# Up projections: seven products in two of three pairs, eight half-size weight tiles, other banks for the second pair

### Which function is being tuned?

```python
def conv_glu_ffn(h, w_up, w_conv, b_conv, w_down):
    a, u = jnp.split(h @ w_up, 2, axis=-1)
    return (jax.nn.gelu(dwconv3(a, w_conv, b_conv)) * u) @ w_down

def conv_ffn(xn, w_up, conv_w, w_down):
    up = xn @ w_up
    a, g = jnp.split(up, 2, axis=-1)
    a = causal_dwconv(a, conv_w)
    return (jax.nn.silu(a) * g) @ w_down
```

### What was edited?

Of the pairs 4 to 21 two of three (W W P, six times) are now by seven products instead of one of two: twelve per layer, not nine. A weight quarter (half of a unit's tile) now has one of eight places in WH and WL, taken in turn, and waits for the quarter eight places back to be used; the making order of a seven-product pair is 22, 11, 12, s1, s2, s4, s3. The second of two neighbouring seven-product pairs keeps its products in half banks of banks 2, 3, 5 and 1 (`sums_in`), and waits for reads of the first: product 2 for `w_read`, product 5 (third in order) for the release of the first pair's second output. VectorE's order becomes a walk over the pairs, with the weight sums of pair x + 1 ahead of the outputs of pair x; of the FL parts three rather than six are made within the walk. The counter `lin_free` starts at 2.

```diff
@@ -184,11 +184,26 @@
 HALF = ("mlq", "mlk", "mlo", "mg")
 
 PAIR0 = 4
-NWINO = 9
+KINDS = "PPPPWWPWWPWWPWWPWWPWWP"
+NWINO = KINDS.count("W")
 HM = S // 2
 HK = KB // 2
 EARLY_F = 6
-assert PAIR0 + 2 * NWINO == FB
+assert len(KINDS) == FB and KINDS.endswith("WP")
+
+PARTS = {"P": ("p0", "p1", "p2", "p3"), "W": ("11", "12", "s1", "22", "s2", "s4", "s3")}
+MAKE = {"P": ("p0", "p1", "p2", "p3"), "W": ("22", "11", "12", "s1", "s2", "s4", "s3")}
+ENDS = {"p1": 1, "s4": 1, "p3": 2, "s3": 2}
+RAW_AT = {"p0": (0, 0), "p1": (0, 1), "p2": (1, 0), "p3": (1, 1), "11": (0, 0), "12": (0, 1), "22": (1, 1),
+          "s1": (1, 1), "s2": (0, 0), "s4": (0, 1), "s3": (1, 0)}
+POS, BEFORE = {}, [0]
+for _m in range(PAIR0, FB):
+    for _q in PARTS[KINDS[_m]]:
+        POS[_m, _q] = len(POS)
+    BEFORE.append(BEFORE[-1] + len(PARTS[KINDS[_m]]) - 2)
+SKIP = -len(POS) % (2 * NSLOT)
+POS = {_k: _p + SKIP for _k, _p in POS.items()}
+AT_POS = {_p: _k for _k, _p in POS.items()}
 SPL = {"x": 0, "mem": 8, "out": 16, "down0": 24, "aout": 32, "down1": 40, "bout": 48}
 NORM = {"x": 0, "mem": 1, "out": 2, "down0": 3, "aout": 4, "down1": 5, "bout": 6}
 
@@ -374,8 +389,8 @@
     oh_ready, ol_ready, bout_read = sem("oh_ready"), sem("ol_ready"), sem("bout_read")
     out_done = sem("out_done")
     xg_ready, x_diff, xd_hi, xd_lo = sem("xg_ready"), sem("x_diff"), sem("xd_hi"), sem("xd_lo")
-    w_hi, w_lo, w_sum, w_prod, w_copy = sem("w_hi"), sem("w_lo"), sem("w_sum"), sem("w_prod"), sem("w_copy")
-    half_hi, half_lo = sem("half_hi"), sem("half_lo")
+    w_hi, w_lo, w_sum, w_used, w_copy = sem("w_hi"), sem("w_lo"), sem("w_sum"), sem("w_used"), sem("w_copy")
+    w_read = sem("w_read")
 
     def col(name, n=0, rows=slice(0, P)):
 
@@ -414,13 +429,51 @@
 
         return t[:, bass.ds(n, 1), :].rearrange("p o s -> p (o s)")
 
-    def up_slots(name):
-
-        return [(U[name] + n) % NSLOT for n in range(NSLOT)]
-
     def quarter(t, s, h):
 
         return t[:, s, h * UW // 2:(h + 1) * UW // 2]
+
+    def made(of_quarter, of_unit, l, m, q, order=MAKE):
+
+        if q in ENDS:
+            return of_unit, U[f"up{l}"] + 2 * m + ENDS[q]
+        names = [n for n in order[KINDS[m]] if n not in ENDS]
+        return of_quarter, l * BEFORE[-1] + BEFORE[m - PAIR0] + names.index(q) + 1
+
+    def used(l, m, q):
+
+        return made(w_used, unit_done, l, m, q, PARTS)
+
+    def used_before(l, m, q):
+
+        p = POS[m, q] - 2 * NSLOT
+        while p >= 0 and p not in AT_POS:
+            p -= 2 * NSLOT
+        if p < 0:
+            return unit_done, U[f"up{l}"] + 2 * PAIR0 + p // 2 + 1
+        return used(l, *AT_POS[p])
+
+    def tile_at(l, m, q):
+
+        p = POS[m, q]
+        return (U[f"up{l}"] + p // 2) % NSLOT, p % 2
+
+    def raw_at(l, m, q):
+
+        j, h = RAW_AT[q]
+        return (U[f"up{l}"] + 2 * m + j) % NSLOT, h
+
+    def sums_in(l, m):
+
+        if KINDS[m - 1] != "W":
+            return WP
+        b = LB[(O[f"up{l}"] + 1) % 2]
+        return {1: b[:, 0:HM], 3: b[:, HM:S], 2: bank[2][:, 0:HM], 7: bank[2][:, HM:S], 5: bank[3][:, 0:HM],
+                6: bank[3][:, HM:S], 4: bank[5][:, 0:HM]}
+
+    def wino_index(l, m):
+
+        return NWINO * l + KINDS[:m].count("W")
 
     def f_name(p, s):
 
@@ -578,51 +631,23 @@
                 for j in range(per):
                     lo(U[name], j, i, per)
 
-        def low_quarter(s, h, s_raw, h_raw):
-
+        def low_quarter(l, m, q):
+
+            (s, h), (s_raw, h_raw) = tile_at(l, m, q), raw_at(l, m, q)
+            pool.wait_ge(*made(w_hi, hi_ready, l, m, q))
             for c in range(2):
                 w = slice(h * UW // 2 + c * 2 * P, h * UW // 2 + (c + 1) * 2 * P)
                 r = slice(h_raw * UW // 2 + c * 2 * P, h_raw * UW // 2 + (c + 1) * 2 * P)
                 last = nc.gpsimd.tensor_tensor(WL[:, s, w], RAW[:, s_raw, r], WH[:, s, w].bitcast(F32), ALU.subtract)
-            return last
+            last.then_inc(made(w_lo, lo_ready, l, m, q)[0], 1)
 
         def up_lows(name, l):
 
             for j in range(2 * PAIR0):
                 lo(U[name], j, 0, 0)
-            s0, s1, s2, s3 = up_slots(name)
-
-            def last_low(l, i):
-
-                pool.wait_ge(hi_ready, U[name] + 2 * (PAIR0 + 2 * i) + 4)
-                low_quarter(s3, 1, s3, 1).then_inc(lo_ready, 1)
-
-            for i in range(NWINO):
-                w = NWINO * l + i
-                u = U[name] + 2 * (PAIR0 + 2 * i)
-                pool.wait_ge(w_hi, 5 * w + 1)
-                low_quarter(s1, 0, s1, 1).then_inc(w_lo, 1)
-                if i:
-                    last_low(l, i - 1)
-                pool.wait_ge(w_hi, 5 * w + 2)
-                low_quarter(s0, 0, s0, 0).then_inc(w_lo, 1)
-                pool.wait_ge(w_hi, 5 * w + 3)
-                low_quarter(s0, 1, s0, 1).then_inc(w_lo, 1)
-                pool.wait_ge(w_hi, 5 * w + 4)
-                low_quarter(s1, 1, s1, 1).then_inc(w_lo, 1)
-                pool.wait_ge(w_hi, 5 * w + 5)
-                low_quarter(s2, 1, s0, 0).then_inc(w_lo, 1)
-                pool.wait_ge(half_hi, 2 * w + 1)
-                low_quarter(s2, 0, s2, 0).then_inc(half_lo, 1)
-                pool.wait_ge(hi_ready, u + 1)
-                low_quarter(s3, 0, s0, 1).then_inc(lo_ready, 1)
-                pool.wait_ge(hi_ready, u + 2)
-                low_quarter(s3, 1, s1, 0).then_inc(lo_ready, 1)
-                pool.wait_ge(hi_ready, u + 3)
-                low_quarter(s2, 1, s2, 1).then_inc(lo_ready, 1)
-                pool.wait_ge(half_hi, 2 * w + 2)
-                low_quarter(s3, 0, s3, 0).then_inc(half_lo, 1)
-            last_low(l, NWINO - 1)
+            for m in range(PAIR0, FB):
+                for q in MAKE[KINDS[m]]:
+                    low_quarter(l, m, q)
 
         for t, v in ((TA[:, 0:P], 1.0), (TA[:, P:2 * P], 0.0), (IDN[:], 0.0), (LO[:], 1.0), (UP[:], 1.0), (EPSC[:], EPS), (ZERO[:], 0.0)):
             nc.gpsimd.memset(t, v).then_inc(consts, 1)
@@ -961,6 +986,8 @@
                     hi(U["fv"], AHEAD, 0, 0)
                 rstd(name, R[:], S, 1.0 / D)
 
+        SUMS = ("s1", "s3", "s2", "s4")
+
         def up(name, l, gain, fn):
 
             def part(n):
@@ -984,9 +1011,21 @@
 
                 hi(u, 0, 0, 0)
 
-            def hi_quarter(s, h, s_raw, h_raw):
-
-                return A_(quarter(WH, s, h), quarter(RAW, s_raw, h_raw), ACT.Copy)
+            def hi_quarter(m, q):
+
+                (s, h), (s_raw, h_raw) = tile_at(l, m, q), raw_at(l, m, q)
+                if q in ("p0", "p2", "11", "22"):
+                    u = U[name] + 2 * m + RAW_AT[q][0]
+                    act.wait_ge(raw_full[u % NSLOT], 16 * (u // NSLOT + 1))
+                elif q in SUMS:
+                    act.wait_ge(w_sum, 4 * wino_index(l, m) + SUMS.index(q) + 1)
+                act.wait_ge(*used_before(l, m, q))
+                A_(quarter(WH, s, h), quarter(RAW, s_raw, h_raw), ACT.Copy).then_inc(made(w_hi, hi_ready, l, m, q)[0], 1)
+
+            def first_copy(m):
+
+                act.wait_ge(*used(l, m, "11"))
+                A_(FIRST, sums_in(l, m)[1], ACT.Copy).then_inc(w_copy, 1)
 
             u0 = U[name]
             whole(u0 + 3)
@@ -1003,50 +1042,31 @@
             diff_hi(2, 1)
             diff_hi(3, 3)
             part(2)
-            s0, s1, s2, s3 = up_slots(name)
-            for i in range(NWINO):
-                w = NWINO * l + i
-                m = PAIR0 + 2 * i
-                u = u0 + 2 * m
-                if i:
-                    act.wait_ge(w_prod, 3 * w)
-                else:
-                    act.wait_ge(unit_done, u - 2)
-                act.wait_ge(raw_full[s1], 16 * ((u + 1) // NSLOT + 1))
-                hi_quarter(s1, 0, s1, 1).then_inc(w_hi, 1)
-                if i:
-                    act.wait_ge(unit_done, u - 2)
-                    hi_quarter(s3, 1, s3, 1).then_inc(hi_ready, 1)
-                act.wait_ge(raw_full[s0], 16 * (u // NSLOT + 1))
-                hi_quarter(s0, 0, s0, 0).then_inc(w_hi, 1)
-                hi_quarter(s0, 1, s0, 1).then_inc(w_hi, 1)
-                if i:
-                    part(m - 2)
-                act.wait_ge(w_sum, 4 * w + 1)
-                hi_quarter(s1, 1, s1, 1).then_inc(w_hi, 1)
-                act.wait_ge(w_sum, 4 * w + 3)
-                act.wait_ge(unit_done, u - 1)
-                hi_quarter(s2, 1, s0, 0).then_inc(w_hi, 1)
-                act.wait_ge(raw_full[s2], 16 * ((u + 2) // NSLOT + 1))
-                hi_quarter(s2, 0, s2, 0).then_inc(half_hi, 1)
-                act.wait_ge(w_sum, 4 * w + 4)
-                act.wait_ge(unit_done, u)
-                hi_quarter(s3, 0, s0, 1).then_inc(hi_ready, 1)
-                hi_quarter(s3, 1, s1, 0).then_inc(hi_ready, 1)
-                part(m - 1)
-                if NWINO - 1 - EARLY_F <= i < NWINO - 1:
-                    f_high(i - (NWINO - 1 - EARLY_F))
-                act.wait_ge(w_prod, 3 * w + 1)
-                A_(FIRST, WP[1], ACT.Copy).then_inc(w_copy, 1)
```

(205 more changed lines are left out.)

### What does the profiler show before the change?

One profiled execution on the slowest core, in us unless ns is written; L12 is line 12 of the kernel. 1 busy time (PEld: TensorE's weight loads), 2 busy tenths in 40 slices (PEclk: granted clock), 3 DMA queues, 4 the chain that ended last, 5 costly groups with the idle time before them and its releaser, 6 DMA issues.

```text
span 2073.8 us, 31464 instructions
## 1 busy us (share of the span) xinstructions
PE 2063.9 (100%) x10848; PEld 1736.9 (84%) x10848; DVE 1178.4 (57%) x2027; ACT 889.6 (43%) x1544; POOL 1307.5 (63%) x1716
## 2 busy tenths in 40 slices
PE   9999999999999999999999999999999999999999
PEld 7788888888899888888888898888777778989887
DVE  6567574334677882233457777413477757687800
ACT  5544465323534353332253344324466655334421
POOL 8553346556587876645457888655554537787853
PEclk9999999999999999999999999999999999999999
DMA  6333222323323233233233333333322222333332
GB/s 234 118 106 114 63 67 83 96 82 122 92 82 109 95 107 111 88 94 101 89 93 98 96 103 107 104 104 102 102 82 82 82 62 82 105 99 102 105 105 75
DMA packets 62716, 204.34 MB, mean 99 GB/s; under 512 B 7056, under 2 KB 8720, under 8 KB 62576
## 3 DMA queue, kind: packets, MB, share of 16 engines
q1 hardware_dynamic: 60624, 201.54, 31.5%
q10 hardware_dynamic: 1952, 0.99, 0.2%
HBM read 199.42 MB, written 2.26 MB: 97 GB/s over the span
## 4 chain that ended last, share of the span: by engine, by line
PE 90%; DVE 6%; DVEq 1%; ACT 1%; issue 1%; DMA 0%; ACTq 0%; SPq 0%
PE bank L1989 21%; PE bank L1990 21%; PE bank L1991 21%; PE bank L2305 4%; PE bank L2304 4%; PE bank L2303 4%; DVE FL L1673 2%; PE bank L2398 1%; PE bank L2424 1%; PE bank L2410 1%; PE bank L2371 1%; PE bank L2373 1%; PE bank L2372 1%; PE bank L2455 1%; PE bank L2043 1%
## 5 line engine op out<-in xcount | busy, mean ns | idle before, releaser
L552 POOL TENSOR_TENSOR WL<-RAW,WH 128x256 fp32r<-128x256 f32 x992 | 778.2, 818 | 594.2 <-ACT WH L734 588.8
L586 POOL TENSOR_TENSOR WL<-RAW,WH 128x256 fp32r<-128x256 f32 x594 | 470.2, 827 | 106.4 <-ACT WH L989 104.5
L1989 PE MATMUL bank<-XH,WH 128*128 128x512 f32 x1256 | 493.6, 393 | 1.4 <-DVE bank L1666 0.6
L1990 PE MATMUL bank<-XL,WH 128*128 128x512 f32 x1256 | 489.3, 390 | 0.0
L1991 PE MATMUL bank<-XH,WL 128*128 128x512 f32 x1256 | 489.1, 389 | 0.0
L734 ACT ACTIVATE WH<-RAW 128x1024 fp32r<-128x1024 f32 (+1 forms) x258 | 258.8, 1011 | 221.5 <-PE bank L1991 194.6
L989 ACT ACTIVATE WH<-RAW 128x512 fp32r<-128x512 f32 x297 | 173.3, 625 | 314.9 <-PE bank L2305 137.3
L1989 PEld LDWEIGHTS bank<-XH,WH 128*128 128x128 f32 x1256 | 235.8, 188 | 53.5 <-issue 2.8
L1991 PEld LDWEIGHTS bank<-XH,WL 128*128 128x128 f32 x1256 | 235.8, 188 | 49.7
L1990 PEld LDWEIGHTS bank<-XL,WH 128*128 128x128 f32 x1256 | 236.0, 188 | 46.7
L1989 PE MATMUL bank<-FH,WH 128*128 128x512 f32 x528 | 206.1, 390 | 0.6 <-DVE FL L1673 0.5
(11 more groups left out here) (388 smaller groups left out, 3667.5 us busy)
## 6 DMA issues: line engine op xcount, KB each, us to landing
RAW<-in_w_up SPq DMA_DIRECT2D x132, 512.0 KB, 3.5
RAW<-in_w_att SPq DMA_DIRECT2D x50, 512.0 KB, 3.5
RAW<-in_w_down SPq DMA_DIRECT2D x48, 448.0 KB, 3.3
RAW<-in_w_down SPq DMA_DIRECT2D x24, 512.0 KB, 3.5
RAW<-in_w_ain SPq DMA_DIRECT2D x24, 512.0 KB, 3.5
RAW<-in_w_fa SPq DMA_DIRECT2D x24, 512.0 KB, 3.5
RAW<-in_w_mrg SPq DMA_DIRECT2D x15, 512.0 KB, 4.1
RAW<-in_w_mrg SPq DMA_DIRECT2D x24, 256.0 KB, 2.7
```

The costliest lines, as they stand in the source:

```text
L552: last = nc.gpsimd.tensor_tensor(WL[:, s, w], RAW[:, s, w], WH[:, s, w].bitcast(F32), ALU.subtract)
L586: last = nc.gpsimd.tensor_tensor(WL[:, s, w], RAW[:, s_raw, r], WH[:, s, w].bitcast(F32), ALU.subtract)
L1989: mm(dst[:, 0:width], WH[:, s, w], a, start=start and k == 0, stop=False)
L1990: mm(dst[:, 0:width], WH[:, s, w], b, start=False, stop=False)
```

### How fast was the old version?

| | before |
|---|---|
| median of 3 runs | 2075.5 us (2075.18 to 2075.77) |
| profiled execution, its own time | 2075.54 us |
| its span | 2073.8 us |
| TensorE busy, share of the span | 2063.9 us, 100% |
| VectorE busy | 1178.4 us, 57% |
| ScalarE busy | 889.6 us, 43% |
| GpSimd busy | 1307.5 us, 63% |
| granted clock of TensorE | 1.00 |
| 700 to 720 us, inside the first up projection: VectorE, ScalarE, GpSimd busy | 16.27, 8.34, 16.54 of 20 us |
| TensorE's matmuls waiting for VectorE's FL, whole span | 0.5 us in 3 waits |

### What did the forecast say?

TensorE was taken to bind the up projections, with the hand-over between neighbouring seven-product pairs expected to bind after the change: 2075.5 + 79 (hand-overs, net of gain) + 9 (layer ends) = 2163 us, range 2125 to 2182.

### What happened to the run time?

The edit cost 6.2% of the run time.

The kernel after takes 2205.3 us (median of 4 runs, 2204.5 to 2206.3) against 2075.6 us, a ratio of 1.0625 (95% interval 1.061 to 1.0639): 130 us slower. The profiled execution has a span of 2203.8 us and a mean granted clock of 0.971, where it was 1.0 before.

A forecast was written before the change was run, and what follows sets the result against it.

The forecast's parts named there:

- the hand-over between two neighbouring seven-product pairs: In the up projections: TensorE stands 4.8 us; against a gain of 0.4 per three pairs +4.4, times 18, +79 us.
- The step that placed the wait: Second pair's third product: TensorE, there at 12.95 us, waits for bank 3 until VectorE finishes the first pair's last sums, 17.8.
- The end of the layer: Before the down projection: three fewer low parts of FL made early, so three more lie there, +2.9 us, times 3, +9.
- The gain: TensorE in the up projections: three more seven-product pairs per layer remove 9 x 0.84 = 7.6 us of work.
- The strongest case for the other side: At the hand-over: VectorE runs ahead, so it costs almost nothing; 7.6 us gained, ends partly lost, 2069 us; faster 0.06.

### Why the direction was right and the size too small

I had predicted 2163 us, 88 us more than before. Measured were 2205 us, 130 us more. Per layer that is 29 us forecast against 43.9 us in the first layer's timeline. Two terms of the sum failed: the hand-over between two neighbouring seven-product pairs was put at 4.8 us and cost 6.4, some 28 us in all, and the entry into the seven-product pairs, put at nothing, cost some 19 us.

- **The main cause is the hand-over between two neighbouring seven-product pairs, as forecast.** VectorE makes the weight sums of the second pair ahead of the output sums of the first. The first weight sum needs a quarter whose place comes free only with the first pair's third product, and TensorE needs the first pair's sums to be out of the way before it can go on. Two such pairs took 26.36 to 26.60 us in the first layer instead of 20.14, some 6.4 us more. That comes to 115 of the 130 us if the first hand-over of each layer, which cannot be read apart from the late entry, is priced like the other fifteen. With the same rotation and orders but no neighbours (nine pairs by seven products, not twelve, and no late entry) the kernel took 2082.1 us. With the weight sums of each second pair cut to 8 of 512 columns it took 2160.0 us, in one run. They started as late in the round as before, 6.76 us behind the first pair's start, and only what follows came earlier.
- **The step that placed the wait named the wrong one.** I had put it ahead of the second pair's third product, which writes a bank that the first pair's last sums are read from. The wait that came first lies three products earlier: the first pair's own seventh product waits for its own first output addition, as it writes into the bank that this addition reads, and VectorE makes that addition behind the four weight sums (TensorE idle 3.67 us, from 667.5 to 671.19). This wait (`lin_free, o + 3`) is in the code of both kernels, with the counter starting at 2 in both; the change moved the weight sums of the next pair ahead of the addition. The chain is the same. With that addition moved ahead of the weight sums this wait went, and 81.6 us of waits came in its place further on; the kernel took 2211.5 us, 6 us more. So the wrong name cost the forecast little: the delay from the first pair's start to its last release was 18.2 us (658.73 to 676.97), I had 17.8.
- **The term of the hand-over was mis-sized, at 4.8 us for 6.4.** About half of what was missing is the clock, for which the sum had no term. The granted clock fell to 0.50 behind the 3.67 us wait, and 25 matmuls took 0.21 us each instead of 0.12, 2.3 us more. By the Trainium skill ("TensorE: Matmul & The Clock Gate", section "What's actually happening") an idle TensorE falls to 1.2 GHz; the trace agrees for this wait, while behind the waits of 1.25 us in the next run the clock stayed at 1.00. With the wait filled by 32 matmuls that nobody reads, the clock stayed at 1.00 in that hand-over too and the kernel took 2192.9 us. That puts the net cost of the clock there at 12.5 us, 0.84 us in the hand-over shown and 0.69 on average, not 18 x 2.3 = 41 us: most of the slow stretch lay over a second wait that would have come anyway, 1.25 us long in that run. The other half, some 0.7 us, is the chain itself: with the clock at 1.00 the two pairs still took 25.63 us, 5.5 more than 20.14. Of that, 0.4 us show in the first pair's last release, for VectorE idled 0.70 us between the first and the second weight sum, waiting for a low part, where I had counted the four sums without a gap.
- **A term was missing: the entry.** From the end of the last plain pair to the end of the first two seven-product pairs there are 12.6 us more than 20.14, 6.2 us above a later hand-over, some 19 us in three layers. Of the 6.2 us, 4.4 are the late start, and by 1.9 us the two pairs take longer than later ones (28.39 us). The rotation is placed so that quarter 22 of the first such pair, made first, waits for the last plain unit; ScalarE idles until 578.10 and TensorE 4.17 us. With two other quarters made ahead of 22 that wait went, but the kernel still took 2203.7 us: what hangs on 22, the first weight sum, comes as late as before (580.12 against 580.25). In the trace the slow clock behind the wait delays the next hand-over too: the first pair's third product was done 6.9 us behind its start instead of 4.3, and VectorE's first sum for the second pair came 9.6 us behind it instead of 6.8. What the clock alone costs here was not tried.
- **The end of the layer cost less than forecast, 1.95 instead of 2.9 us,** and in another place. TensorE did not wait for a late FL, but 1.79 us for the scaling that frees a bank for the down projection, ahead of which VectorE now makes six low parts rather than three.
- **The gain was as forecast, by the length of the pairs.** Where nothing waits, a seven-product pair still takes 10.07 us and a plain one 10.91, so three pairs per layer at 0.84 us less are 7.6 us in all. The hand-overs outweigh it 15 times.
- **The strongest case for the other side did not occur.** It needed VectorE to run ahead of the weight sums, but they start when TensorE has done the third product (a 3.40 us idle of VectorE ahead of them), so VectorE cannot run ahead, however idle it is.

Summed per layer: 6 x 6.4 for the hand-overs, 6.2 for the entry, 1.95 for the end, less 2.5, is 44 us, or 132 us in three layers against the 130 measured.

### What carries over to other kernels?

When two blocks of work that used to alternate become neighbours, follow one hand-over by latency, not by load: here VectorE, ScalarE and GpSimd all had idle time, and a chain of five steps on four engines still cost 6.4 us each time, the slow clock included. Where several waits hang on the same chain, taking one away moves the loss to the next, so change the chain (its order, or the place it waits for), and test a named wait by removing it alone. A wait of some microseconds on TensorE should be priced with the slow matmuls behind it, but only as far as they do not hide a further wait.

### What did the runs show of the hardware?

- Behind a wait of 3.67 us the granted clock was 0.50 for 5.4 us, and matmuls 256 wide started 0.213 us apart instead of 0.12. In the fifteen hand-overs that are not the first of their layer 16 to 25 matmuls went at this spacing. The Trainium skill ("TensorE: Matmul & The Clock Gate", section "Wait — 56ns, not 53.3ns?") has the spacing at the lower level as the width divided by 1.2 GHz, 0.213 us for 256 columns; this trace agrees.
- Behind a wait of 1.25 us, with TensorE otherwise kept at work, the clock stayed at 1.00 over the whole stretch from 658.1 to 683.8 us. With the weight sums cut to 8 columns there were fourteen waits of 1.80 to 1.82 us; behind six of them 16 or 17 matmuls went at the slow spacing, behind the other eight none.
- The wait of 4.17 us at the entry of the first layer was followed by a slow stretch of 5.8 us (582.17 to about 588.0), longer than that of the hand-over.
- With VectorE's weight sums cut to 8 columns GpSimd's 648 subtractions took 772 ns each on average instead of 814, though nothing was changed in them. Why was not tried.
